# Moving the chunk kernels of a state-space branch to another attention stage, a third projection bank, and gate tiles loaded ahead of weights

**Profiler page.** The page is one execution under the profiler, slowest core; times in us unless marked ns, Lnnn a source line. Parts: engine busy times, 40 slices in busy tenths (PEclk is TensorE's granted clock), DMA queues, the critical chain, the costliest instruction groups (busy, mean ns, idle before and its releaser), DMA issues.

```text
span 878.1 us, 18681 instructions; the slowest of 8 cores (865.6 to 878.1 us)
## 1 busy us (share of the span) xinstructions
PE 719.0 (82%) x5785; PEld 402.9 (46%) x5785; DVE 493.7 (56%) x990; ACT 412.5 (47%) x838; POOL 464.2 (53%) x941
## 2 busy tenths in 40 slices
PE   0566889996687798869886887889599898998996
PEld 0534547444444554456454444647244343443442
DVE  2479779895587667856875123473364333333432
ACT  3579655673257557656765354554332021121220
POOL 3689999918999999999999960000000000000000
PEclk9999989998799799889997988999799999999999
DMA  9749552016364456867894822144820310502304
GB/s 199 209 123 190 56 92 73 32 56 135 31 81 45 85 68 85 106 120 96 104 115 137 201 85 85 48 124 133 263 84 1 132 61 1 191 1 73 120 0 144
DMA packets 108664, 87.46 MB, mean 100 GB/s; under 512 B 78336, under 2 KB 93016, under 8 KB 106712
## 3 DMA queue, kind: packets, MB, share of 16 engines
q1 hardware_dynamic: 80088, 65.27, 27.1%
q0 software_dynamic: 25504, 16.52, 16.8%
q10 hardware_dynamic: 2976, 4.49, 1.5%
HBM read 83.66 MB, written 33.54 MB: 133 GB/s over the span
## 4 chain that ended last, share of the span: by engine, by line
PE 61%; DVE 10%; DMA 9%; ACT 8%; issue 8%; SPq 3%; DVEq 0%; ACTq 0%
PE ps L303 60%; DMA zal<-za_d 2%; SPq L342 2%; ACT PT L1224 2%; DMA za_d<-zas 2%; DVE qbf L1286 2%; DMA xin<-x 2%; DVE HB L1286 1%; DVE xnb L1292 1%; DMA ut_d<-UT 1%; ACT rden L1204 1%; ACT rden L1203 1%; DVE ps L1286 1%; ACT sq L1063 1%; DMA szr<-szb_d 1%
## 5 line engine op out<-in xcount | busy, mean ns | idle before, releaser
L303 PE MATMUL ps<-WA,xnT 128*128 128x128 bf16 (+1 forms) x1024 | 166.2, 318 | 45.1 <-DVE qbf L1286 40.9
L303 PEld LDWEIGHTS ps<-WA,xnT 128*128 128x128 bf16 x1024 | 80.7, 102 | 120.9 <-issue 76.7
L303 PE MATMUL ps<-xnT,wg 128*128 128x512 bf16 x512 | 115.8, 379 | 0.0
L1286 DVE TENSOR_TENSOR PT<-PT,s_band 128x1024 bf16<-128x1024 bf16 (+2 forms) x64 | 56.5, 883 | 82.6 <-ACT PT L1224 82.4
L1279 ACT ACTIVATE sga<-ps,bias 128x512 f32<-128x512 f32 x32 | 22.0, 686 | 135.8 <-PE ps L303 135.8
L1224 ACT ACTIVATE PT<-ps 128x1024 bf16<-128x1024 f32 (+2 forms) x64 | 61.3, 958 | 45.7 <-PE ps L303 43.9
L303 PEld LDWEIGHTS ps<-xnT,wg 128*128 128x128 bf16 x512 | 50.1, 98 | 60.4
L493 POOL TENSOR_TENSOR SX<-SUE,PRE 128x64 bf16<-128x64 f32 x127 | 69.6, 548 | 0.0
L303 PE MATMUL ps<-wo,mixT 128*128 128x512 bf16 x256 | 55.9, 379 | 10.9 <-DVE mixT L1286 10.9
L303 PE MATMUL ps<-QKT 64*128 64x128 bf16 (+3 forms) x624 | 50.0, 288 | 17.7 <-ACT PT L1224 13.6
L493 POOL TENSOR_TENSOR PRE<-M,NEWR 128x128 f32<-128x128 f32 x127 | 60.3, 475 | 0.0
(11 more groups left out here) (190 smaller groups left out, 1487.2 us busy)
## 6 DMA issues: line engine op xcount, KB each, us to landing
xin<-x SPq DMA_DIRECT2D x16, 512.0 KB, 8.6
xres<-x SPq DMA_DIRECT2D x16, 512.0 KB, 4.0
out<-xres SPq DMA_DIRECT2D x16, 512.0 KB, 4.4
VA<-vtok SPq DMA_DIRECT2D x64, 64.0 KB, 3.2
wg_d<-w_in POOLq DMA_DIRECT2D x4, 1024.0 KB, 12.0
za_d<-zas ACTq DMA_DIRECT2D x16, 256.0 KB, 2.0
zal<-za_d SPq DMA_DIRECT2D x16, 256.0 KB, 2.7
wg<-wg_d SPq DMA_DIRECT2D x4, 1024.0 KB, 12.9
```

The lines of the kernel that those rows point to most:

```text
L303: return T.matmul(out, lhsT, rhs, start=start, stop=stop, skip_group_check=True)
L1286: return V.tensor_tensor(out=out, in0=in0, in1=in1, op=op)
```

**Old kernel.**

| what | value |
|---|---|
| times of the kernel before, two runs | 877.74 and 945.85 us, median 911.79 |
| the profiled execution: time, span of the slowest core | 879.2 us, 878.1 us |
| spans of the eight cores | 865.6 to 878.1 us |
| granted TensorE clock, mean of each core | 0.941 to 0.948 |
| busy: TensorE, VectorE, ScalarE, GpSimd | 719.0, 493.7, 412.5, 464.2 us |
| share of the chain that ended last: TensorE, VectorE, DMA, ScalarE, issue | 61%, 10%, 9%, 8%, 8% |

**Computes.**

```python
def reference(x, ...):                      # x (8, 2048, 1024), one layer
    h = rms_norm(x, norm_w)
    u_a, z_a, q, k, v, z_b, g = split(h @ w_in)      # 512, 512, 1536, 512, 512, 512, 2048 columns
    q, k = rope_partial(rms_norm(q)), rope_partial(rms_norm(k))
    # 8 slots x 3 patterns (window, dilation): (128,1), (512,4), (2048,16), merged by log-sum-exp
    attn = merge(dilated_band_attention(q[p], k, v, *pattern[p]) for p in range(3))
    y_b = (attn * silu(z_b)) @ w_proj_attn
    y_s = gelu(bidir_s5(u_a, ...))          # per group: x_t = A x_(t-1) + B u_t, y = C x + D u, both directions
    val, gate = split(y_s @ w_glu + b_glu)
    y_a = (val * sigmoid(gate) * silu(z_a)) @ w_proj_ssm
    mix = sigmoid(g_a) * y_a + sigmoid(g_b) * y_b
    return x + mix @ w_out
```

**Patch.** Four things. (1) SyncE stores UT before the z_b gate tiles. (2) `k_group` and `k_evac` move from stage 0 (two in each of rounds 0 to 3) to stage 3 (one in each of rounds 1 to 8, evacuated a round later), all into bank 3, with the B factors kept in a copy `BBk` and the tiles in TMP; the gate tiles then rotate over three banks, and the stores of Kall stand behind the load of UTr. (3) From the seventh projection tile of each stage on, bank 2, where the values had been, is a third projection bank. (4) The last six gate tiles have buffers of their own and are loaded in front of the weights of the mixing and the output. A memset is done later and as float32 words.

```diff
+ZAL = [0, 1] * 5 + [2, 3, 4, 5, 6, 7]
...
+    M.BBk = sb("BBk", HB_ + 14336, [128, 2, 32, 16], BF16)
+    M.Kall = [sb("Kall%d" % i, TMP + 1920 * i, [16, 4, 15, 16], BF16) for i in range(2)]
...
+    M.zal = [sb("zal%d" % i, a, [128, 512], F32) for i, a in enumerate(
+        [PT_, PT_ + 2048] + [SCAN + 2048 * i for i in range(4)] + [QK0 + 12288, QK0 + 14336])]
...
+    def proj_bank(n):
+
+        hp, i = divmod(n, 16)
+        return (i - 4) % 3 if hp and i >= 4 else n % 2
...
         v_orders(0)
         load_WA(1)
+        Y.wait_ge(S("ut"), 8)
+        Y.wait_ge(S("utv"), 8)
+        Y.dma_start(out=ut_d, in_=M.UT[:].rearrange("p g c -> p (g c)")).then_inc(S("d_ut"), 16)
         for q in range(16):
             Y.wait_ge(S("zb"), q + 1)
             Y.dma_start(out=szb_d[q % 4, :, 512 * (q // 4):512 * (q // 4) + 512], in_=M.szb[q % 3][:]).then_inc(S("d_szb%d" % (q % 3)), 16)
-        Y.wait_ge(S("ut"), 8)
-        Y.wait_ge(S("utv"), 8)
-        Y.dma_start(out=ut_d, in_=M.UT[:].rearrange("p g c -> p (g c)")).then_inc(S("d_ut"), 16)
-        Y.wait_ge(S("d_ut"), 16)
-        Y.wait_ge(S("s_mm"), 32)
-        for u in range(8):
-            Y.wait_ge(S("kall"), u + 1)
-            Y.dma_start(out=kall_d[:, ...], in_=M.Kall[u % 2][:]).then_inc(S("d_kall%d" % (u % 2)), 16)
...
         Y.dma_start(out=M.UTr[:].rearrange("p g c -> p (g c)"), in_=ut_d).then_inc(S("d_ssm"), 16)
+        for u in range(8):
+            Y.wait_ge(S("kall"), u + 1)
+            Y.dma_start(out=kall_d[:, ...], in_=M.Kall[u % 2][:]).then_inc(S("d_kall%d" % (u % 2)), 16)
...
         def load_za(n):
-            if n >= 2:
+            if n < 2:
+                Y.wait_ge(S("pv"), 64)
+            elif n < 10:
                 Y.wait_ge(S("glu_sz"), n - 1)
-            else:
-                Y.wait_ge(S("pv"), 64)
-            Y.dma_start(out=M.zal[n % 2][:], in_=za_d[n]).then_inc(S("d_zal%d" % (n % 2)), 16)
-
-        for n in range(10):
+            elif n == 10:
+                Y.wait_ge(S("conv"), 16)
+            elif n == 14:
+                Y.wait_ge(S("y_mm"), 16)
+            Y.dma_start(out=M.zal[ZAL[n]][:], in_=za_d[n]).then_inc(S("d_zal%d" % (n % 2) if n < 10 else "d_zall"), 16)
+
+        for n in range(16):
             load_za(n)
-        Y.wait_ge(S("y_mm"), 16)
         for i in range(4):
             n = (0, 2, 1, 3)[i]
             Y.dma_start(out=M.wg[n][:], in_=wg_d[i]).then_inc(S("d_wg%d" % n), 16)
             if i == 1:
                 Y.dma_start(out=M.wpa[:], in_=wpa_d).then_inc(S("d_wpa"), 16)
         Y.dma_start(out=M.wo[:], in_=wo_d).then_inc(S("d_wo"), 16)
-        for n in range(10, 16):
-            load_za(n)
...
# proj (tensor)
-            if n >= 2:
+            if hp and i == 6:
+                T.wait_ge(S("v_ev"), 4 * hp + 4)
+            elif hp >= 2 and i < 2 or hp and i > 6:
+                T.wait_ge(S("qn"), n - 2)
+            elif n >= 2:
                 T.wait_ge(S("qn"), n - 1)
             for kt in range(8):
-                ins = mm(ps[n % 2][:], ...)
+                ins = mm(ps[proj_bank(n)][:], ...)
# k_group
+            elif u == 0:
+                T.wait_ge(S("bbk"), 1)
+                T.wait_ge(S("qkt"), 64)
...
-                    o_ = ps[6 + u % 2][32 * d:32 * d + 16, gl * 128:(gl + 1) * 128]
+                    r0 = 64 * (u % 2) + 32 * d
+                    o_ = ps[3][r0:r0 + 16, gl * 128:(gl + 1) * 128]
# gate
-            if n >= 4:
-                T.wait_ge(S("za_ev"), n - 3)
+            if n >= 3:
+                T.wait_ge(S("za_ev"), n - 2)
...
-                if hp == 0 and t < 4:
-                    k_group(2 * t)
-                    k_group(2 * t + 1)
-                if hp == 0 and t == 6:
-                    T.wait_ge(S("kall"), 8)
+                if hp == 3 and 1 <= t < 9:
+                    k_group(t - 1)
...
# vector, before and in the rounds
-        V.memset(M.VA[1][:, :, :, 64:128], 1.0).then_inc(S("va_two"), 1)
...
-                if hp == 0 and t < 4:
-                    k_evac(2 * t)
-                    k_evac(2 * t + 1)
+                if hp == 0 and t == 0:
+                    V.tensor_copy(out=M.BBk[:], in_=M.BBb[:]).then_inc(S("bbk"), 1)
+                if hp == 0 and t == 4:
+                    V.memset(M.VA[1][:, :, :, 64:128].bitcast(F32), ONES).then_inc(S("va_two"), 1)
...
+                if hp == 3 and 2 <= t < 10:
+                    k_evac(t - 2)
...
-                        if a == 0:
-                            V.wait_ge(S("kall"), 8)
```

More of the change, by code:

```diff
@@ L20 @@
 TWO_PI = 2 * math.pi
+ONES = float(np.array([0x3F803F80], dtype=np.uint32).view(np.float32)[0])
 def host_consts():
@@ L271, in build @@
     M.CT = sb("CT", SCAN + 4608, [128, 2, 32, 16], F32)
-    M.Kall = [sb("Kall%d" % i, HB_ + 4096 + 1920 * i, [16, 4, 15, 16], BF16) for i in range(2)]
-    M.Dm = sb("Dm", HB_ + 8192, [16, 32, 16], F32)
-    M.Ktmp = [sb("Ktmp%d" % i, HB_ + 10240 + 256 * i, [16, 4, 16], F32) for i in range(2)]
+    M.BBk = sb("BBk", HB_ + 14336, [128, 2, 32, 16], BF16)
+    M.Kall = [sb("Kall%d" % i, TMP + 1920 * i, [16, 4, 15, 16], BF16) for i in range(2)]
+    M.Dm = sb("Dm", TMP + 4096, [16, 32, 16], F32)
+    M.Ktmp = [sb("Ktmp%d" % i, TMP + 6144 + 256 * i, [16, 4, 16], F32) for i in range(2)]
     M.UTr = sb("UTr", QK0, [128, 32, 256], BF16)
@@ L282, in build @@
     M.zas = [sb("zas%d" % i, TMP + 8192 + 2048 * i, [128, 512], F32) for i in range(2)]
-    M.zal = [sb("zal%d" % i, PT_ + 2048 * i, [128, 512], F32) for i in range(2)]
+    M.zal = [sb("zal%d" % i, a, [128, 512], F32) for i, a in enumerate(
+        [PT_, PT_ + 2048] + [SCAN + 2048 * i for i in range(4)] + [QK0 + 12288, QK0 + 14336])]
     M.Ysb = sb("Ysb", QK1, [128, 8, 512], BF16)
@@ L412, in sync_program @@
             Y.dma_start(out=szb_d[q % 4, :, 512 * (q // 4):512 * (q // 4) + 512], in_=M.szb[q % 3][:]).then_inc(S("d_szb%d" % (q % 3)), 16)
-        Y.wait_ge(S("ut"), 8)
-        Y.wait_ge(S("utv"), 8)
-        Y.dma_start(out=ut_d, in_=M.UT[:].rearrange("p g c -> p (g c)")).then_inc(S("d_ut"), 16)
-        Y.wait_ge(S("d_ut"), 16)
-        Y.wait_ge(S("s_mm"), 32)
-        for u in range(8):
-            Y.wait_ge(S("kall"), u + 1)
-            Y.dma_start(out=kall_d[:, 8 * (u // 2) + u % 2:8 * (u // 2) + 8:2], in_=M.Kall[u % 2][:]).then_inc(S("d_kall%d" % (u % 2)), 16)
         for hp in range(1, 4):
@@ L433, in sync_program @@
         Y.dma_start(out=M.UTr[:].rearrange("p g c -> p (g c)"), in_=ut_d).then_inc(S("d_ssm"), 16)
+        for u in range(8):
+            Y.wait_ge(S("kall"), u + 1)
+            Y.dma_start(out=kall_d[:, 8 * (u // 2) + u % 2:8 * (u // 2) + 8:2], in_=M.Kall[u % 2][:]).then_inc(S("d_kall%d" % (u % 2)), 16)
         Y.wait_ge(S("d_kall0"), 64)
@@ L713, in proj @@
                 T.wait_ge(S("d_waq"), 16 * hp) if hp else T.wait_ge(S("wa_cast"), 5)
-            if n >= 2:
+            if hp and i == 6:
[3 more added lines that the diff above has]
+            elif n >= 2:
                 T.wait_ge(S("qn"), n - 1)
             for kt in range(8):
-                ins = mm(ps[n % 2][:], xnT[:, kt, 128 * i:128 * (i + 1)], M.WA[:, kt, 0:4, :], kt == 0, kt == 7)
+                ins = mm(ps[proj_bank(n)][:], xnT[:, kt, 128 * i:128 * (i + 1)], M.WA[:, kt, 0:4, :], kt == 0, kt == 7)
             ins.then_inc(S("pq"), 1)
@@ L725, in values @@
             if i == 0:
+                if hp:
+                    T.wait_ge(S("qn"), 16 * hp)
                 T.wait_ge(S("d_waq"), 16 * hp) if hp else T.wait_ge(S("wa_cast"), 5)
@@ L875, in products @@
                     T.wait_ge(S("d_vin"), 256 * (hp + 1))
+                    if hp == 1:
+                        T.wait_ge(S("va_two"), 1)
             for hh in range(2):
@@ L895, in k_group @@
                 for d in range(2):
-                    o_ = ps[6 + u % 2][32 * d:32 * d + 16, gl * 128:(gl + 1) * 128]
+                    r0 = 64 * (u % 2) + 32 * d
+                    o_ = ps[3][r0:r0 + 16, gl * 128:(gl + 1) * 128]
                     for k, ca in enumerate((M.CAre, M.NCAim)):
-                        ins = mm(o_, M.BBb[rows, k, 16 * d + g2, :],
+                        ins = mm(o_, M.BBk[rows, k, 16 * d + g2, :],
                                  ca[rows, 16 * d + g2, d:d + 8, :].rearrange("p j h -> p (j h)"), k == 0, k == 1)
@@ L908, in gate @@
                 T.wait_ge(S("qkt"), 64)
-            if n >= 4:
-                T.wait_ge(S("za_ev"), n - 3)
+            if n >= 3:
+                T.wait_ge(S("za_ev"), n - 2)
             tb, v = GLU_TB[n // 4], n % 4
             for kt in range(8):
-                ins = mm(ps[n % 4][:], M.wza[:, kt, v * 128:(v + 1) * 128], xnT[:, kt, 512 * tb:512 * (tb + 1)], kt == 0, kt == 7)
+                ins = mm(ps[n % 3][:], M.wza[:, kt, v * 128:(v + 1) * 128], xnT[:, kt, 512 * tb:512 * (tb + 1)], kt == 0, kt == 7)
             ins.then_inc(S("za_mm"), 1)
@@ L941, in tensor_program @@
         T.wait_ge(S("za_ev"), 16)
+        T.wait_ge(S("kall"), 8)
```

(54 more changed lines are left out.)

**After the run.** The kernel now needs 1.4% less time.

The changed kernel takes 868.29 us (median of 11 runs, 865.75 to 870.66), the kernel before 881.34 us (median of 10 runs). The ratio is 0.9863, 95% interval 0.9839 to 0.9886: faster by 12 us or 1.4% by the ratio (13 us by the medians). The forecast was 855 us with a range of 842 to 868.

What follows compares the result with a forecast made beforehand. The prediction took three TensorE waits as decisive, with the first gate tile capped by wza's landing after nine casts. It summed 878 - 13 + 2 - 11 = 856 us, 855 with a little less clock loss; range 842 to 868.

Steps and rivals of the forecast that it cites:

- the direction: Whole kernel: faster by over 2% with chance 0.72, within 2% 0.24, slower 0.04.
- the wait for wza: First gate tile: wza's load waits for all nine GpSimd casts, so about 15 us become a new TensorE wait.
- four terms of the sum: Whole kernel: 13 us gained by the first gate, 2 lost in stage 3, 11 gained in late GLU, a little less clock loss.
- the order of the late loads: Late GLU: TensorE waits 12.6 us for sgt; with six gate tiles ahead of the weights, about 11 us go.
- the third bank: Attention stages 1 and 2: shortens TensorE's waits for qbf by an estimated 3 us each.
- 27 to 30 us up to the first gate tile: Attention up to the first gate tile: TensorE could arrive 27 to 30 us earlier, near 452 instead of 480.7.
- 13 us are kept: First gate tile: moves from 480.7 to about 467.5 us, just after wza lands at 467.2.
- the scan as untouched: GpSimd's scan and casts: the change doesn't touch the scan; last cast issued at 440.6 us, wza landing at 467.2.
- where 2 were forecast: Attention stage 3: chunk groups cost TensorE an estimated 3 us, gate stores collide with loads; counted as +2 us.
- 1 us less clock loss: Whole kernel: a little less clock loss takes the sum from 856 to 855 us.
- The way to the slow side: Stage 3: evacuations, stores and reloads serialise, giving back 13 us and 30 more; weights delay the mixing: about 897 us.

**Why the prediction was wrong: the direction and the wait for wza held, four terms of the sum came out too good.**

The measured time went from 881.34 to 868.29 us, ratio 0.9863. The prediction said faster, by 23 us to 855; it was half of that, outside its range of 842 to 868.

**Main cause of the measured 12 us: the order of the late loads.** With the loads of the last six gate tiles put back behind the weights, the changed kernel took 881.13 us and its ratio to the kernel before was 0.9986 (0.9955 to 1.0016). The kernel before with these loads alone moved to the front took 872.65 us, ratio 0.9915 (0.9876 to 0.9955). In both directions TensorE's wait in the GLU for `sgt`, the tile that needs the loaded gate tile, goes between about 12 and 3 us, and the stretch from the last gate tile to the first matmul with wg between 102 or 103 and 92 or 93 us. This term was forecast as 11 us; the traces give 9.0, since 2.4 to 4.0 us of the wait for sgt stay on each core. What the other three parts add is small and not settled: by the ratios 1 us without the new order of loads (0.9986) and 5 us with it (0.9915 to 0.9863, intervals that overlap), by the mean spans of the profiled executions 3.4 and 2.4 us.

**Main cause of what did not arrive: TensorE's time went into a wait for wza.** The prediction said that moving the chunk kernels, the store of UT and the third bank would free 27 to 30 us up to the first gate tile, and that about 15 of them would become a wait, since wza's load stands behind nine casts that GpSimd issues in step with its scan. The mechanism was right and its wait larger: 28.4 us on the slowest core, 23.8 on the mean. When the load waited for wza's own cast alone, the kernel took 850.82 us, 17.5 less; the same edit in the kernel before gave a ratio of 0.9988 (0.9957 to 1.0018), so the wait was hidden there and the change uncovered it. Up to the first gate tile the three parts freed 32.8 us on the mean of the cores (23.8 of wait and 9.0 of earlier start), more than the 27 to 30 forecast; the forecast failed on what was kept of it.

**The step that failed: "13 us are kept".** That was the difference of 480.7 and 467.5 us on one core, the first gate tile before and the landing of wza. On the mean of the cores 9.0 us came, and more than half of it was lost again before the end. The forecast added 13 us of gain, 2 of loss, 11 of gain and 1 of gain to 23; the traces have 9.0 of gain, 3.2 of loss, 9.0 of gain and 1.9 of loss, together 12.9:

- The landing of wza, which caps the gain, moved. The prediction took the scan as untouched. From its first step to the last cast it takes 240.6 us before and 244.2 after, on the mean; 241.0 with the late loads alone and 244.6 in the changed kernel with wza's load waiting for its own cast only. One of its instructions, in the kernel before and the changed one between 200 and 440 us, then in the changed one between 441 and 471 us, while VectorE is nearly idle:

```profile
L493 POOL TENSOR_TENSOR PRE<-M,NEWR 128x128 f32<-128x128 f32 x95 | 45.4, 477 | 0.0
...
L501 POOL TENSOR_TENSOR PRE<-M,NEWR 128x128 f32<-128x128 f32 x93 | 46.5, 500 | 0.0
...
L501 POOL TENSOR_TENSOR PRE<-M,NEWR 128x128 f32<-128x128 f32 x13 | 6.0, 459 | 0.0
```

  The means of the six instructions of a step add up to 2645, 2693 and 2479 ns. In the changed kernel GpSimd completes 100 instructions in the 40 us up to 440 and 109 in the next 40; in the kernel before it is 102 and 102. Between 200 and 440 us VectorE does 48 masks instead of 39 on the slowest cores, since the attention is denser. A VectorE with less to wait for slowing GpSimd, and through GpSimd the casts, is a reading that fits; no run isolates it, as TensorE and ScalarE are idle in the same stretch as VectorE. The Trainium skill, page "SBUF — State Buffer", section "Who interferes with whom", says that a VectorE instruction with two SBUF inputs contends with a GpSimd instruction that reads SBUF; the masks and the scan are such a pair, and the trace agrees in sign. The last cast itself then took less (released 19.5 us after its issue instead of 22.1), and wza's load took 6.2 us instead of 5.2 with the reload of UTr issued right behind it. wza lands at 469.5 us, 1.6 later than before.
- The baseline was one core. On the mean the first gate tile was at 479.0 us before, not 480.7, and at 470.0 after.
- Stage 3, the last attention stage, became longer by 3.2 us (54.3 to 57.5), where 2 were forecast. The chunk kernels are in it now; with the late loads alone, where they are not, it takes 53.7.
- The mixing, which the change does not touch, became longer by 1.9 us (216.1 to 218.0). On the slowest cores of before and after the granted clock between 660 and 840 us is 1.00 and 0.98, and some matmuls with wg take 438 ns instead of 379. The prediction had counted on 1 us less clock loss. In the changed kernel the two cores whose clock falls least between 620 and 840 us (0.97 or more in every stretch of 20 us) need 215.9 us for the mixing; the two with 0.91 in two stretches need 220.4 and 221.0. The cause of the drop stays open: in the trace of before one core has it too, and it is there with the late loads alone (217.5 us) and with them put back (218.1).

On the slowest core nothing measurable is left of the first three parts by themselves: the ratio with them and without the new order of loads was 0.9986 (0.9955 to 1.0016), where 11 us had been forecast. The mean span of the profiled executions keeps 3.4 us (873.4 to 870.0), the mean of the cores over all runs that the ratio uses 0.2 us (870.7 to 870.5). How much of the 9 us goes to each of the losses is read from one trace of each kernel and is open to a microsecond or two.

**The third bank is worth nothing here.** The prediction gave it 3 us in each of two stages, ahead of the wait for wza. With two banks the changed kernel took 866.97 us (ratio 0.9857, 0.9823 to 0.9891), the same, while the wait for wza was 12.5 us instead of 23.8: the bank frees 11 us rather than 6, and all of it is waited off. With that wait removed, the third bank brought the first gate tile 9.4 us forward and was worth about 6 us by the ratios (0.9674 against 0.9742, four executions each, intervals that overlap a little).

**The way to the slow side** was stage 3 serialising on stores and reloads. It shows in small: with wza's load waiting for its own cast, so that the gate tiles come 23 us earlier, ScalarE waits 11.9 us for their stores instead of 4.4, and stage 3 takes 63.6 us instead of 57.5. In the changed kernel itself that wait is shorter than before the change (4.4 against 8.3 us on the slowest cores).

**What to carry to other kernels.**

When a change frees time ahead of a wait, find what releases that wait and whether the change moves the releaser too: here a load that needed one cast waited for nine, and 24 of the 33 us that three parts had freed went into that wait. A semaphore that counts several transfers should be divided where the first consumer needs only one; in the kernel before that division showed nothing, because the load was held by other waits anyway and TensorE came later still. Take differences between milestones on the mean of the cores: in one execution the cores differ by up to 13 us at the same milestone, and the slowest core after need not be the slowest before (core 5 and core 2 here).

**What the runs showed of the hardware that was not expected.**

- GpSimd's scan up to the last cast ran 1.5% slower (240.6 to 244.2 us) beside denser attention stages: 243.2 to 244.6 us on the mean in each of the five kernels that have them, 240.3 to 241.0 in the three that have not. That VectorE is the reason is not isolated.
- A cast of 2 MB of weights issued by GpSimd released the next load after 22.1 us before and 19.5 after with the same bytes, with the 16 DMA engines busy for a share of 0.74 instead of 0.91 between 442 and 462 us (mean of the cores). That less other traffic is the reason is inferred, not isolated.
- The clock in the mixing fell for parts of it in more cores after the change (0.98 instead of 1.00 on the slowest) although the work there is the same: four cores have a stretch of 20 us at 0.91 to 0.93 after 640 us, one had before. The mixing took 1.9 us more.
